# GpSimd's power for the Delta stage's norms, two heads turned ahead of the last chunk, a new order at the program's end, and filler matmuls at its start

### What is the reference?

```python
def gdn_mixer(...):
    ...                                     # chunks of 64 tokens, one after the other
    _, o_inter = lax.scan(step, state0, xs)
    o = from_chunks(jnp.moveaxis(o_inter, 0, 2))
    o = rms_norm(o, o_gain).reshape(bsz, s, GDN_WIDTH).astype(xn.dtype)
    return (o * jax.nn.silu(z)) @ w_out
...
h = layer_norm(ALPHA * h + swiglu(h, ...), ln2_g[i], ln2_b[i])    # the last step of the program
```

### Which lines change?

- The mean and the power -0.5 of the Delta head norms are made by GpSimd, between two parts of its loop over weight slots, in place of VectorE, ScalarE and the Newton step; VectorE's multiplications by them move to earlier turns.
- TensorE turns heads 0 and 1 ahead of the products of the last chunk, and ScalarE makes them high ahead of taking the last chunk's rows. Heads 4 to 7 are turned after the join's first slot of the first half, not after its second.
- In the last join TensorE finishes tile 2 before it begins the last two slots of tile 3. Tile 2 is standardised by ScalarE; VectorE takes tile 3 half by half, with its root made by GpSimd, and then finishes tile 2. Rows of tiles 3 and 2 are stored in halves.
- At the start TensorE runs 96 bf16 matmuls of 128 columns, and 14 more after each of the first two turned tiles; ScalarE takes the first turned tile before it rounds the first weights.
- In the fox stage a semaphore of its own behind a root is replaced by the engine's step semaphore.

```diff
             def out_factors(k):                                   # GpSimd
+                u, y = [out_norms[:, m, OUT_BATCHES[k]] for m in (0, 1)]
+                pool.wait_ge(gdn["out_squares"], (24, 28, 32)[k])
+                pool.tensor_scalar(u, u, 1.0 / P, RMS_EPS, ALU.mult, ALU.add).then_inc(gdn["out_means"], 1)
+                pool.wait_ge(gdn["out_means"], k + 1)
+                pool.tensor_tensor(y, u, exponents[:, OUT_BATCHES[k]], ALU.pow).then_inc(gdn["out_roots"], 1)
...
+            with pool.Fori(1, gdn_join + 1) as n:
...
+            for k in range(3):
+                out_factors(k)
+            with pool.Fori(gdn_join + 1, n_pairs) as n:
...
+            pool.wait_ge(last_variance, 1)
+            pool.tensor_scalar(stat[:, 3:4], soft[:, 7:8], LN_EPS, None, ALU.add).then_inc(pool_step, 1)
+            pool.wait_ge(pool_step, 10)
+            pool.tensor_tensor(stat[:, 11:12], stat[:, 3:4], exponents[:, 0:1], ALU.pow).then_inc(early_rows, 1)
...
+            def keep_clock(n):                                    # TensorE
+                for _ in range(n):
+                    pe.matmul(bank[7][:, 0:P], ident_b[:], mask_b[:], start=True, stop=True)
+            keep_clock(96)
...
                         turn_rows(st["filled"] // 8, xn if st["norm"] == "rms" else x, tt)
+                        keep_clock(14)
...
                         if half:
-                            for h in range(4, GDN_V):
-                                turn_out(h, st["gated"] - KT)
                             pe.wait_ge(gated_raw, st["gated"])
                         for n in range(2):
+                            if n and not half:
+                                for h in range(4, GDN_V):
+                                    turn_out(h, st["gated"] - KT)
...
-                    for b in range(3):
+                    for b in range(2 if st["last"] else 3):
                         add_slot(early, b, b == 0)
...
+                    if st["last"]:
+                        add_slot(early, 2)
+                        add_slot(late, 2)
+                        add_slot(early, 3)
...
+                            if (tt, g, part) == (TT - 1, 1, 3):
+                                turn_out(0, st["gated"])
+                                turn_out(1, st["gated"])
                             (write_state if part % 2 else read_state)(2 * tt + part // 2, g)
...
-                    for h in range(4):
+                    for h in (2, 3):
                         turn_out(h, st["gated"])
...
+                        transposed_high(0)                        # ScalarE, first norm
                         weights_high(0, 0)
-                        transposed_high(0)
                         transposed_high(1)
...
+                        if (tt, g, turn) == (TT - 1, 1, RECURRENCE_TURNS[3]):
+                            high(st, 0)
+                            high(st, 1)
                         if turn in RECURRENCE_TURNS[1::2]:
                             take_out(2 * tt + RECURRENCE_TURNS.index(turn) // 2, g)
...
-                        if (tt, g, turn) == (TT - 1, 1, BUILD_TURNS + 13):
-                            out_root(0)
-                        if (tt, g, turn) == (TT - 1, 1, RECURRENCE_TURNS[2]):
-                            out_root(1)
...
-                        for tt in (2, 3):                         # VectorE, last norm
-                            add(tt)
-                            statistics(tt)
-                            normalise_rows(tt)
+                        add(2)
+                        variance(2)
+                        factors(2)
+                        for m in range(2):
+                            add(3, (m,))
...
+                            link(dve.bn_stats(stat[:, 16 + 6 * m:22 + 6 * m], x[:, 3, row_halves[m]]))
+                        dve.bn_aggr(soft[:, 6:8], stat[:, 16:28]).then_inc(last_variance, 1)
...
+                        link(dve.scalar_tensor_tensor(x[:, 3], x[:, 3], soft[:, 6:7], norm_w[:], ALU.subtract, ALU.mult))
+                        dve.wait_ge(early_rows, 3)
+                        for half in row_halves:
+                            dve.scalar_tensor_tensor(x[:, 3, half], x[:, 3, half], stat[:, 11:12], norm_b[:, half],
+                                                     ALU.mult, ALU.add).then_inc(out_rows, 1)
+                        dve.wait_ge(rows_ready, TT * nth_fill + 3)
+                        link(dve.tensor_tensor(x[:, 2], x[:, 2], norm_w[:], ALU.mult))
+                        for half in row_halves:
+                            dve.tensor_tensor(x[:, 2, half], x[:, 2, half], norm_b[:, half], ALU.add).then_inc(out_rows, 1)
...
                     gate(0)                                       # VectorE, Delta
                     gate(1)
-                    out_mean(2)
                     low(st, 0)
-                    out_factors(2)
+                    low(st, 1)
+                    gate(2)
+                    gate(3)
+                    low(st, 2)
                     out_normalise(3, 4, 4)
```

More of the change, by code:

```diff
@@ L299, in six_mixer_stack @@
         soft = sb("softmax_statistics", C0 + 2.875, [P, 32])
+        exponents = sb("minus_one_half", C0 + 4.25, [P, 32])
         s_raw = sb("small_raw", C0 + 3, [P, KT, 16])
@@ L402, in six_mixer_stack @@
         row_factors = sem("row_factors_ready")
-        early_rows = sem("early_output_tile_normalised")
+        early_rows = sem("output_rows_done_by_pool")
+        last_variance = sem("last_tile_variance")
         residual_rows = sem("residual_tile_scaled")
@@ L434, in six_mixer_stack @@
             "out_taken", "squares", "sums", "means", "roots", "normed", "rows_turned")}
-        fox_rsqrt = sem("fox_head_norms_done")
         gla = {n: sem("gla_" + n) for n in (
@@ L621, in _ @@
                 if st["kind"] == "join" and st["last"]:
[L622 to L628, removed]
+                    rows = out[0].rearrange("(t p) d -> p t d", p=P)
+                    for tt in range(2):
+                        sp.wait_ge(early_rows, tt + 1)
+                        sp.dma_start(rows[:, tt], x[:, tt]).then_inc(stored, 16)
+                    for n, (tt, m) in enumerate(((3, 0), (3, 1), (2, 0), (2, 1))):
+                        half = slice(COLS * m, COLS * m + COLS)
+                        sp.wait_ge(out_rows, n + 1)
+                        sp.dma_start(rows[:, tt, half], x[:, tt, half]).then_inc(stored, 16)
+                    sp.wait_ge(stored, 16 * 6)
         @block.gpsimd
@@ L657, in _ @@
             pool.memset(chunk_tri[0:CHUNK, CHUNK:], 0.0).then_inc(consts, 1)
+            pool.memset(exponents[:], -0.5).then_inc(pool_step, 1)
             def split(pair, odd):
@@ L664, in split, with out_factors @@
                         .then_inc(w_split, 1)
+            def out_factors(k):
+                u, y = [out_norms[:, m, OUT_BATCHES[k]] for m in (0, 1)]
[3 more added lines that the diff above has]
+                pool.tensor_tensor(y, u, exponents[:, OUT_BATCHES[k]], ALU.pow).then_inc(gdn["out_roots"], 1)
             for odd in range(2):
                 split(0, odd)
-            with pool.Fori(1, n_pairs) as n:
+            gdn_join = next(st["pair"] for st in stages if st["kind"] == "join" and st["gdn"])
+            with pool.Fori(1, gdn_join + 1) as n:
+                for odd in range(2):
+                    split(n, odd)
+            pool.wait_ge(pool_step, 7)
+            for k in range(3):
+                out_factors(k)
+            with pool.Fori(gdn_join + 1, n_pairs) as n:
                 for odd in range(2):
@@ L675, in _ @@
                 pool.tensor_tensor(x[:, tt], x[:, tt], norm_w[:], ALU.mult).then_inc(pool_step, 1)
-                pool.wait_ge(pool_step, 7 + tt)
+                pool.wait_ge(pool_step, 8 + tt)
                 pool.tensor_tensor(x[:, tt], x[:, tt], norm_b[:], ALU.add).then_inc(early_rows, 1)
+            pool.wait_ge(last_variance, 1)
+            pool.tensor_scalar(stat[:, 3:4], soft[:, 7:8], LN_EPS, None, ALU.add).then_inc(pool_step, 1)
+            pool.wait_ge(pool_step, 10)
+            pool.tensor_tensor(stat[:, 11:12], stat[:, 3:4], exponents[:, 0:1], ALU.pow).then_inc(early_rows, 1)
         @block.tensor
@@ L1031, in _ @@
                         add_slot(late, b, b == 0)
-                    add_slot(early, 3).then_inc(w_used[early % 2], 1)
-                    add_slot(late, 2)
+                    if st["last"]:
+                        add_slot(early, 2)
+                        add_slot(late, 2)
+                        add_slot(early, 3)
+                    else:
+                        add_slot(early, 3).then_inc(w_used[early % 2], 1)
+                        add_slot(late, 2)
                     by_pair = st["norm"] in ("ln1", "ln2") and not st["last"]
@@ L1732, in _ @@
                         all_slots_high()
-                        for tt in range(2):
+                        for tt in range(3):
```

(49 more changed lines are left out.)

### Where does the old version spend its time?

The page is one execution under the profiler, slowest core; times in us unless marked ns, Lnnn a source line. Parts: engine busy times, 40 slices in busy tenths (PEclk is TensorE's granted clock), DMA queues, the critical chain, the costliest instruction groups (busy, mean ns, idle before and its releaser), DMA issues.

```text
span 2475.0 us, 33492 instructions
## 1 busy us (share of the span) xinstructions
PE 2365.7 (96%) x13336; PEld 1919.8 (78%) x13336; DVE 970.8 (39%) x1737; ACT 908.4 (37%) x1546; POOL 939.6 (38%) x710
## 2 busy tenths in 40 slices
PE   7999999999999979999999989999999999999997
PEld 5877787868768967877787657888888888888885
DVE  5434245235635533643314774422203354422203
ACT  4334435143434553344423553322313323322311
POOL 3423343134410013341343322554554554455544
PEclk9999999999989979999999999999999999999998
DMA  5332222022300013323222112233232223322231
GB/s 145 69 68 68 78 86 85 35 51 100 102 35 3 3 35 70 76 78 59 79 81 91 49 55 69 87 101 102 70 135 85 95 93 102 103 93 94 85 132 55
DMA packets 136738, 191.82 MB, mean 78 GB/s; under 512 B 30992, under 2 KB 84624, under 8 KB 136608
## 3 DMA queue, kind: packets, MB, share of 16 engines
q1 hardware_dynamic: 127296, 183.61, 24.7%
q10 hardware_dynamic: 9312, 6.35, 1.0%
HBM read 187.84 MB, written 2.10 MB: 77 GB/s over the span
## 4 chain that ended last, share of the span: by engine, by line
issue 56%; POOL 28%; PE 14%; DVE 1%; DMA 1%; POOLq 0%; ACT 0%; SPq 0%; DVEq 0%; ACTq 0%
POOL weights_low L663 28%; PE bank L694 5%; PE bank L695 5%; PE bank L696 5%; DMA weights_raw<-in_fox_w_in_dram 1%; POOLq L668 0%; DVE x L2335 0%; DVE x L2359 0%; POOLq L662 0%; DVE x L2333 0%; ACT weights_high L1569 0%; DVE row_statistics L2309 0%; DVE row_statistics L2367 0%; DVE xt_low L2346 0%; ACT x_normalised L1665 0%
## 5 line engine op out<-in xcount | busy, mean ns | idle before, releaser
L663 POOL TENSOR_TENSOR weights_low<-weights_raw,weights_high 128x512 fp32r<-128x512 f32 x688 | 926.6, 1378 | 1512.0 <-ACT weights_high L1569 1512.0
L694 PE MATMUL bank<-xt_high,weights_high 128*128 128x512 f32 (+1 forms) x1600 | 609.3, 381 | 9.7 <-POOL weights_low L663 6.9
L696 PE MATMUL bank<-xt_high,weights_low 128*128 128x512 f32 (+1 forms) x1600 | 598.3, 374 | 0.0
L695 PE MATMUL bank<-xt_low,weights_high 128*128 128x512 f32 (+1 forms) x1600 | 597.4, 373 | 0.0
L1569 ACT ACTIVATE weights_high<-weights_raw 128x1024 fp32r<-128x1024 f32 x344 | 344.8, 1051 | 681.9 <-PE bank L696 673.9
L694 PEld LDWEIGHTS bank<-xt_high,weights_high 128*128 128x128 f32 x1600 | 302.9, 189 | 73.8 <-POOL weights_low L663 13.2
L696 PEld LDWEIGHTS bank<-xt_high,weights_low 128*128 128x128 f32 x1600 | 302.4, 189 | 54.1
L695 PEld LDWEIGHTS bank<-xt_low,weights_high 128*128 128x128 f32 x1600 | 302.9, 189 | 50.3
L694 PE MATMUL bank<-weights_high,xt_high 128*128 128x512 f32 x512 | 205.9, 402 | 8.4 <-DVE xt_low L2346 5.7
L696 PE MATMUL bank<-weights_high,xt_low 128*128 128x512 f32 x512 | 200.5, 392 | 0.0
L695 PE MATMUL bank<-weights_low,xt_high 128*128 128x512 f32 x512 | 199.9, 390 | 0.0
(11 more groups left out here) (393 smaller groups left out, 2974.0 us busy)
## 6 DMA issues: line engine op xcount, KB each, us to landing
weights_raw<-in_fox_w_in_dram SPq DMA_DIRECT2D x64, 512.0 KB, 5.7
weights_raw<-in_ffn_w_gate_dram SPq DMA_DIRECT2D x44, 512.0 KB, 3.7
weights_raw<-in_ffn_w_up_dram SPq DMA_DIRECT2D x44, 512.0 KB, 4.6
weights_raw<-in_ffn_w_down_dram SPq DMA_DIRECT2D x40, 512.0 KB, 4.4
weights_raw<-in_gla_w_in_dram SPq DMA_DIRECT2D x24, 512.0 KB, 4.1
weights_raw<-in_gdn_w_in_dram SPq DMA_DIRECT2D x24, 512.0 KB, 4.4
weights_raw<-in_attn_w_qkv_dram SPq DMA_DIRECT2D x24, 512.0 KB, 4.3
weights_raw<-in_conv_w_in_dram SPq DMA_DIRECT2D x24, 512.0 KB, 4.5
```

The source lines that it names most:

```text
L663: pool.tensor_tensor(w_lo[:, odd, k], raw[:, odd, k], w_hi[:, odd, k].bitcast(F32), ALU.subtract)\
L694: pe.matmul(out_ap, lh, rh, start=first, stop=False)
L695: pe.matmul(out_ap, lh, rl, start=False, stop=False)
L696: return pe.matmul(out_ap, ll, rh, start=False, stop=last)
```

### How fast was the old version?

| what | value |
| --- | --- |
| median of three runs | 2474.17 us (2473.94 to 2475.27) |
| the profiled execution's own time | 2476.82 us |
| its span in the trace | 2475.0 us |
| mean granted TensorE clock | 0.982 |
| busy: TensorE matmul / VectorE / ScalarE / GpSimd | 2365.7 / 970.8 / 908.4 / 939.6 us |
| TensorE busy, granted clock, 880 to 910 us (last chunks) | 23.70 us, 0.71 |
| TensorE busy, granted clock, 910 to 945 us (heads gated, join opens) | 24.60 us, 0.71 |
| TensorE busy, 0 to 30 us | 13.63 us |
| TensorE busy, 2440 to 2475 us (program's end) | 17.57 us |

### Faster or slower?

Change in run time: -1.2%.

The kernel after took 2442.64 us (median of four runs, 2442.03 to 2442.91) beside 2474.09 us before: ratio 0.9876, 95% interval 0.9865 to 0.9888, or 31.4 us less. The profiled execution after took 2442.03 us with a span of 2440.3 us and a mean granted clock of 0.991 (0.982 before). TensorE's matmuls are busy for 2360.2 us of it (2365.7 before): nearly the same work, with fewer waits and fewer matmuls at the lower clock.

What follows compares the result with a forecast made beforehand. TensorE was taken to set the pace nearly everywhere (2365.7 of 2475.0 us busy), so only its waits or slow running could pay. Savings of about 11.5 us (Delta end), 6 (program end) and 1 (start) gave 2456 us, between 2450 and 2463.

Steps and rivals of the forecast that it cites:

- the start: First 25 us: earlier first tile and raised clock bring the first product forward from 19.21; counted as 1 us.
- the program's end: Tail behind the last matmul: tile 2 complete 2.7 us earlier, VectorE ends near 2465.5 instead of 2471.6; about 6 us less.
- the Delta stage's end: TensorE's waits before turned heads and join: 7.7 + 3.2 + 1.7 - 1, about 11.5 us less; join opens near 915.
- The strongest way to the other side: Delta stage: GpSimd's unpriced power delays VectorE's turns and holds up the last chunks, giving 2477 us; chance of slower 0.02.

Runs made afterwards that it cites:

- start and end alone: The kernel after with its whole Delta part (roots, turned heads, gates, join) undone, the rest kept: 2465.85 us beside 2474.08 before, ratio 0.9967.
- the kernel before with fillers 170 us later: The kernel before plus 42 unread matmuls on TensorE ahead of the solve step that waits for table loads: 2468.24 us beside 2472.8, ratio 0.9983.

### Why was the prediction wrong?

The forecast was 2456 us with a range of 2450 to 2463; the kernel took 2442.64 us, 31.4 us below the 2474.09 of before. The direction was right, and the start and the program's end came out within 1.5 us of their terms. The term of the Delta stage's end came out at half of what was measured, because it left out a wait of TensorE and the lower clock behind that wait.

**The main cause of the outcome** is that the roots of the Delta head norms left ScalarE. With GpSimd's power alone, in the old order, the kernel took 2461.51 us, 11.3 us less than the 2472.8 of before beside it; with the new order but the roots on ScalarE it took 2457.07 us, 14.4 us more than with the full change. The reason is less the loads' own time than where they stood: two table loads of 1.28 us in ScalarE's program, in front of a step of the last triangular solve, made TensorE wait 2.95 us, and the granted clock, 1.00 until then, was 0.50 from 894 to 927 us. With just those two loads put back into the changed kernel it took 2449.92 us, 7.3 us more; with the loads back and TensorE kept busy through the wait by 42 matmuls that nothing reads, 2444.43 us. So by the medians about 5.5 of the 7.3 us were the clock, and about 1.8 the wait itself. These sizes are loose, since one of the four runs with the wait filled took 2449.56 us; the traces show the same split without the rest of the program. From the solve step to the end of the last chunk's products TensorE took 18.8 us with the two loads back, 12.5 us with the wait filled and 12.5 us in the kernel after, although that step starts no earlier with the wait filled.

**The Delta stage's end, forecast 11.5 us, measured 23.2 us. This is the step that failed.** The sum took 7.7 us for a join that opens near 915 us in place of 922.81, as the waits in front of turning and of the join's first tiles (2.39 and 4.63 us) go; 3.2 us for the wait in front of the join's second half; 1.7 us of matmuls at the lower clock behind that one; and 1 us lost to turning two heads earlier. It named the table loads of ScalarE, four for two roots, but counted only those of the later roots; there is an earlier root, of the first 24 columns, whose loads lie on the path through the solve. And it took the last chunks' length as fixed. Measured between the solve step that waited and the end of the last chunk's products, the stretch was 894.33 to 912.11 us before, or 17.8 us, and 887.97 to 900.48 us after, or 12.5 us, with 1.33 us of turned heads in the latter: more than 5 us that the forecast booked as a loss of 1 us. The wait itself gave another 2.4 us (2.95 to 0.57). The join's first matmuls, which had run at 1.2 GHz before (0.43 us from start to start), now start 0.23 us apart, some 9 times 0.2 us, or 1.8 us. These three together are about 10 us, and with the 11.5 that were forecast they make nearly all of the 23.2. The forecast had priced the lower clock only behind the last of the waits.

The Trainium skill, "TensorE: Matmul & The Clock Gate", section "What's actually happening", says that "the default state is throttled, and activity releases the throttle"; the trace agrees, with 1.00 before the wait and 0.50 behind it, and with 1.00 through the same wait when it was filled with matmuls. The return does not show as plainly: with the two loads back the clock stayed at 0.50 from 888 to 906 us, although TensorE counts as busy for 16.58 of these 18 us.

**The new order** was counted right as a mechanism, but it depends on the power. With the roots on ScalarE, turning heads 0 and 1 ahead of the last chunk made that chunk wait 5.03 us for the second root. By the ratios, order without the power gave 0.9967 - 0.9937 = 0.0030, about 7 us, and the power in the old order 1 - 0.9948 = 0.0052, about 13 us: 20 of the 23 us. The traces agree: from the solve step ahead of the one that waited to the join's last matmul they show 85.1 us before, 71.8 with the power alone, 76.3 with the new order alone and 61.4 after, or 13.3, 8.8 and 23.7 us less. The rest of 2 or 3 us appears only with both, or is noise: the intervals are about 0.0015 to either side.

**The program's end, forecast 6 us**: the tail from the last matmul to the end of the span went from 17.4 to 10.7 us, 6.7 us less. VectorE was to end near 2465.5 us, 6 us earlier; measured from the last matmul it ended 8.2 us behind it in place of 14.0, 5.9 us earlier. The other 0.9 us lies behind VectorE's end (2.5 us in place of 3.4), where the last rows are now stored in halves; the halves were not tried alone. **The start, forecast 1 us**: 2.5 us, and as much is there already at the first product with the last two turned tiles (34.09 in place of 36.56 us). The replaced semaphore of the fox stage was not tried alone; up to the first attention weights the trace leaves nothing for it. In the three traces with the old start ScalarE rounds the first weights from 15.17 to 15.35 us, in the five with the new one from 13.55 to 14.36, each time after a wait that the profile puts down to their DMA; their second half follows (20.06 in place of 22.50 us), and GpSimd's subtraction behind it paces the products. The forecast had that second half arriving as late as before. Why that wait ends earlier was not tried, nor what the added matmuls at the start give without the earlier first tile. With start and end alone the kernel was 8.2 us faster than before; forecast 7, by the traces some 9.

**The strongest way to the other side** (GpSimd's power takes so long that VectorE, standing behind it, holds up the last chunks, and the time is 2477 us) did not come about. GpSimd's power does take long, 4.19 us for 24 columns and 1.01 us for 4, but the first batch was ready at 884.47 us and VectorE took it at 887.09, and the only wait for it in the Delta stage is 0.16 us.

### What carries over to other kernels?

When an engine's program holds something that can run at any time (here a root with two table loads) between steps of a chain that TensorE waits for, look at what stands directly behind it in that program, not only at who needs its result. Price a wait of TensorE with the clock behind it: read the granted clock of the stretch that follows, and count its busy time there at both levels. Filling the wait with matmuls that nothing reads is a cheap test of how much of the price is the clock.

### What did the runs show of the hardware?

- A wait of about 3 us cost more behind it than in itself. In the changed kernel with the two loads back, the clock was 0.50 from 888 to 906 us although TensorE counts as busy for 16.58 of these 18 us (3.94 and 12.64), and the first join matmuls were still 0.4 to 0.6 us apart (0.23 after the third); with the wait filled the same stretches show 1.00 and 0.88.
- The clock also moves without any change of the code. Between 710 and 740 us all of these kernels spend some time at the lower level, but not the same time: the kernel before and the kernel before with fillers 170 us later are the same program up to there, and their stretches of 10 us show

```profile
710.00:720.00 10.00, 10.00 (x31) 5.29 (x30) 7.33 (x12) 0.00 (x0) 0.00 (x0) 0.77 0.00 2
720.00:730.00 10.00, 9.10 (x33) 7.24 (x31) 2.23 (x6) 4.88 (x8) 0.00 (x0) 0.50 0.01 2
730.00:740.00 10.00, 10.00 (x66) 7.73 (x65) 3.57 (x8) 0.98 (x2) 0.00 (x0) 0.88 0.00 0
```

  for the first, and 0.69, 0.80 and 1.00 for the second. The two traces are 1.8 us apart at 700 us, and the same solve matmul starts at 765.2 us in one and at 760.9 us in the other. Two single traces can so differ by 4 us for no reason in the code; the two traces of before and after differ by 34.7 us in span where the medians differ by 31.4. What sets the length of these stretches was not tried.
- GpSimd's power grew with the columns, though not in proportion: 0.58 us for one column, 1.01 for 4, 4.19 for 24, all on 128 partitions.
- A table load with its activation took 1.54 us (890.57 to 892.11 us for the first of the pair), both in succession 3.05 us. The Trainium skill, "ScalarE: Activation LUTs", section "What ACT_TABLE_LOAD costs", has 1.283 us for the load and 1.38 us more for a drain. The load agrees; the drain does not show here, since the load starts 0.02 us behind the end of the activation before it (890.55 us), and its own activation 1.30 us behind the start of the load.
- Beside VectorE's 1024 columns of two tensors, GpSimd's addition to a single column took 1.20 us, and 0.19 us for 4 columns elsewhere; this is one instance, and that VectorE's work made it slower was not tried. At the end of the changed program the chain of waits runs through GpSimd's work on tiles 0 and 1 (2422.28 to 2431.94 us) into that addition and the power, and from there through VectorE to its end. GpSimd holds VectorE up by only 0.86 us there.
